# Six att buffers instead of four between the product and the transpose of stick-breaking attention

### What is the reference?

```python
def stick_breaking_block(q_blk, k_pre, v_pre, q_start):
    z = jnp.einsum("bqhd,bkhd->bhqk", q_blk, k_pre) * scale
    mask = s[None, :] < t[:, None]
    sp = jnp.where(mask, jax.nn.softplus(z), 0.0)
    r = lax.cumsum(sp, axis=3, reverse=True)
    a = jnp.exp(jnp.where(mask, z - r, -jnp.inf))
    return jnp.einsum("bhqk,bkhd->bqhd", a, v_pre)
...
    p = rms_norm(h, pre_mix_g[l]) @ w_in[l]          # conv inputs, q, k, v, two gates
    y_conv = conformer_conv(p_glu, dw_w[l], dw_b[l], conv_ln_g[l], conv_ln_b[l], w_conv_out[l])
    y_attn = stick_breaking_attention(q, k, v).reshape(B, L, ATTN_W) @ w_attn_out[l]
    mix = (g_conv * y_conv + g_attn * y_attn) @ w_o[l]
    h = h + rms_norm(mix, post_mix_g[l])
    u = rms_norm(h, pre_ffn_g[l])
    a, b = jnp.split(u @ w_ffn_in[l], 2, axis=-1)
    h = h + rms_norm((jax.nn.silu(a) * b) @ w_ffn_out[l], post_ffn_g[l])
```

### What does the change do?

`att` gets two more buffers of 2048 bytes, in the place of the persistent region where `sqj5` lies, which only the feed-forward stage writes; `sqj5` keeps its own 2048 bytes there. The product, the transpose and PE's wait go round six buffers and six semaphores instead of four.

```diff
-    sqj5 = sb("sqj5", [128, D], BF16, o); o += 2048
+    att45 = [sb("att%d" % i, [128, 1024], BF16, o + 2048 * (i - 4)) for i in (4, 5)]
+    sqj5 = sb("sqj5", [128, D], BF16, o); o += 4096
...
-    att = [sb("att%d" % i, [128, 1024], BF16, o + 2048 * i) for i in range(4)]; o += 8192
+    att = [sb("att%d" % i, [128, 1024], BF16, o + 2048 * i) for i in range(4)] + att45; o += 8192
...
-        s_att = [sem("att%d" % i) for i in range(4)]
+        s_att = [sem("att%d" % i) for i in range(6)]
...
-            k = c - (4 * fc + g)
+            k = 4 * (c - (4 * fc + g))
...
-            for i in range(4):
-                pe.wait_ge(s_att[i], 16 * (k + 1))
+            for i in range(k, k + 4):
+                pe.wait_ge(s_att[i % 6], 16 * (i // 6 + 1))
...
-                    mm = pe.matmul(ob[64 * hh:64 * hh + 64, q0:512], v[:, 4 * ck + kt + 1, 64 * hh:64 * hh + 64], attT[k % 2][:, kt, hh, q0:512],
+                    mm = pe.matmul(ob[64 * hh:64 * hh + 64, q0:512], v[:, 4 * ck + kt + 1, 64 * hh:64 * hh + 64], attT[k // 4 % 2][:, kt, hh, q0:512],
...
-                        if k >= 4:
-                            dve.wait_ge(s_att[k % 4], 16 * (k // 4))
-                        dve.tensor_tensor(out=att[k % 4][:, 0:2 * w].rearrange("p (t h k) -> p h t k", h=2, k=128),
+                        if k >= 6:
+                            dve.wait_ge(s_att[k % 6], 16 * (k // 6))
+                        dve.tensor_tensor(out=att[k % 6][:, 0:2 * w].rearrange("p (t h k) -> p h t k", h=2, k=128),
...
-                                           in_=att[k % 4][:, 0:2 * w]).then_inc(s_att[k % 4], 16)
+                                           in_=att[k % 6][:, 0:2 * w]).then_inc(s_att[k % 6], 16)
```

### What did one profiled run look like?

One profiled execution on the slowest core, in us unless ns is written; L12 is line 12 of the kernel. 1 busy time (PEld: TensorE's weight loads), 2 busy tenths in 40 slices (PEclk: granted clock), 3 DMA queues, 4 the chain that ended last, 5 costly groups with the idle time before them and its releaser, 6 DMA issues.

```text
span 1924.9 us, 31413 instructions; the slowest of 8 cores (1901.0 to 1924.9 us)
## 1 busy us (share of the span) xinstructions
PE 1512.6 (79%) x9926; PEld 679.9 (35%) x10056; DVE 1176.7 (61%) x1500; ACT 1003.0 (52%) x1541; POOL 232.3 (12%) x331
## 2 busy tenths in 40 slices
PE   3898788778888788855332269999599999999998
PEld 2434234233333333431110024444244444444443
DVE  3498699898998989987779733333333223242222
ACT  5676567676766667777787611111344234253211
POOL 3101011101010110011232301110011000000000
PEclk9777789898988899975555579999799999999999
DMA  8887969677879587677777874423668163343231
GB/s 175 102 111 126 99 112 119 106 123 110 121 108 123 94 116 117 113 156 147 156 157 129 180 103 44 44 23 66 208 178 238 71 235 132 129 178 111 108 110 44
DMA packets 425744, 236.79 MB, mean 123 GB/s; under 512 B 375520, under 2 KB 400224, under 8 KB 417904
## 3 DMA queue, kind: packets, MB, share of 16 engines
q0 software_dynamic: 121840, 134.76, 34.1%
q1 hardware_dynamic: 303744, 100.02, 29.3%
HBM read 179.53 MB, written 34.60 MB: 111 GB/s over the span
## 4 chain that ended last, share of the span: by engine, by line
PE 45%; DVE 19%; issue 11%; DMA 10%; ACT 7%; SPq 6%; DVEq 1%; POOL 1%; ACTq 0%; POOLq 0%
PE pp L1196 15%; DVE left L887 15%; PE pp L1012 11%; PE pp L1208 8%; DMA attT<-att 5%; SPq L938 4%; PE pp L533 3%; DMA ls<-yc_d 2%; DVE att L908 2%; SPq L927 2%; PE pp L1170 2%; ACT nt L807 1%; PE pp L784 1%; DMA wsl<-wffin_bf 1%; ACT tk L810 1%
## 5 line engine op out<-in xcount | busy, mean ns | idle before, releaser
L887 DVE TENSOR_TENSOR_SCAN left<-nt,left 128x513 bf16<-128x513 f32 x384 | 478.6, 1288 | 4.9 <-ACT nt L807 4.5
L810 ACT ACTIVATE tk<-pp 128x1024 bf16<-128x1024 f32 (+2 forms) x320 | 287.8, 900 | 207.0 <-DVE att L908 205.5
L807 ACT ACTIVATE nt<-pp 128x1024 f32<-128x1024 f32 (+2 forms) x320 | 289.2, 904 | 63.2 <-PE pp L756 35.3
L1196 PE MATMUL pp<-u2T,wsl 128*128 128x512 bf16 x1378 | 308.8, 381 | 13.4 <-DVE hT L1318 6.5
L752 PE MATMUL pp<-kp,qp 64*128 64x512 bf16 (+3 forms) x640 | 132.6, 408 | 146.8 <-ACT tk L810 129.0
L908 DVE TENSOR_TENSOR att<-tk,left 128x1024 bf16<-128x1024 bf16 (+2 forms) x320 | 202.8, 634 | 67.2 <-DMA attT<-att 67.0
L887 DVE TENSOR_TENSOR_SCAN left<-nt 128x129 bf16<-128x129 f32 (+3 forms) x256 | 197.2, 813 | 35.5 <-ACT nt L807 35.3
L1196 PEld LDWEIGHTS pp<-u2T,wsl 128*128 128x128 bf16 x1408 | 137.0, 98 | 180.3 <-issue 20.6
L1318 DVE TENSOR_TENSOR hT<-pp,sl 128x512 bf16<-128x512 f32 x88 | 60.2, 690 | 226.1 <-PE pp L1196 218.5
L533 PE MATMUL pp<-uT,wsl 128*128 128x512 bf16 (+1 forms) x615 | 144.4, 368 | 16.2 <-ACT yst L568 6.8
L1208 PE MATMUL pp<-wfo,hT 128*128 128x512 bf16 x690 | 151.8, 379 | 5.7 <-DVE hT L1318 5.0
(11 more groups left out here) (116 smaller groups left out, 1673.0 us busy)
## 6 DMA issues: line engine op xcount, KB each, us to landing
wsl<-wffin_bf POOLq DMA_DIRECT2D x44, 1024.0 KB, 5.6
wsl<-wo_bf POOLq DMA_DIRECT2D x16, 1024.0 KB, 6.3
wffin_bf<-w_ffn_in POOLq DMA_DIRECT2D x22, 512.0 KB, 7.8
xt<-x SPq DMA_DIRECT2D x16, 512.0 KB, 5.7
yc_d<-yst POOLq DMA_DIRECT2D x32, 256.0 KB, 3.3
ls<-yc_d POOLq DMA_DIRECT2D x32, 256.0 KB, 3.6
la<-yc_d POOLq DMA_DIRECT2D x32, 256.0 KB, 6.1
h<-x SPq DMA_DIRECT2D x16, 512.0 KB, 6.6
```

The costliest lines, as they stand in the source:

```text
L807: act.activation(out=nt[k % 3][:, :, 512 - w:512], in_=z[:, :, 512 - w:512], func=AF.Sigmoid, scale=-0.125).then_inc(s_nt, 2)
L810: act.activation(out=tk[k % 3][:, :, 512 - w:512], in_=z[:, :, 512 - w:512], func=AF.Sigmoid, scale=0.125).then_inc(s_tk, 1)
L887: dve.tensor_tensor_scan(out=left[:, par, i, hh, 513 - w:514][:, ::-1], data0=nt[k % 3][:, hh, 512 - w:513][:, ::-1], data1=nt[k % 3][:, h ...
L1196: mm = pe.matmul(bank(2 * r + k), w[:, kc, 256 * k + fi * 128:256 * k + (fi + 1) * 128], u2T[g % 2][:, kc, :], start=kc == 0, stop=kc == K ...
```

### How fast was the old version?

| what | value |
|---|---|
| time, median of 3 runs | 1926.46 us (1923.97 to 1933.58) |
| the profiled execution's own time | 1926.42 us |
| span of its slowest core (core 4) | 1924.9 us; the cores 1901.0 to 1924.9 us |
| busy over the span | PE 1512.6, DVE 1176.7, ACT 1003.0, POOL 232.3 us |
| 150 to 850 us (700 us) | DVE 640.38, PE 566.57, ACT 482.84 us busy; PE clock 0.89, DMA share 0.78 |
| 850 to 1080 us (230 us) | DVE 187.97, ACT 177.12, PE 84.29 us busy; PE clock 0.55 |
| 1080 to 1131 us (51 us) | DVE 28.48, ACT 17.97, PE 11.94 us busy |
| first matmul of the mixing | at about 1131 us |

### Faster or slower?

Run time went down by 0.98%.

The kernel became faster: the ratio of its time to the time before is 0.9902, with a 95% interval from 0.9874 to 0.9929, which is about 19 us of 1930. The profiled execution took 1908.26 us, against 1926.42 us before. Runs in which a die's cores took longer at a lower granted clock are left out of every ratio, time and mean here.

A forecast was written before the change was run, and what follows sets the result against it. The prediction took the DVE to set the attention's pace. Of its 52.4 us of buffer waits, less PE's 23.6, two thirds of the remaining 28.8 counted: 19 us, from 1926 to 1908 us, between 1892 and 1924.

The forecast's parts named there:

- the DVE's wait for a free `att` buffer: Attention, before each DVE product: the change removes waits of this kind, 52.4 us in 19 stalls from 60 to 1100 us.
- Two more buffers, worth 6.4 us, cover all the stalls, the longest being 6.0 us: DVE's products in the attention: two more units, about 6.4 us, exceed the longest stall, 6.0 us; the mean is 2.8 us.
- A backlog of the transposes' queue is made good later: Attention's transpose queue: it catches up after a backlog, since on most units it waits for the DVE; no separate size given.
- Where PE waits too, the DVE's wait turns into one for `nt`: Attention: PE's 23.6 us of waits are subtracted from the DVE's 52.4; two thirds of the remaining 28.8 count, 19 us.
- The DVE's waits at the end of the attention are without value: From 1080 us: the DVE's 14.6 us of waits cost nothing beside the 25.9 us for which PE then waits.
- The stages behind the attention are untouched: Everything after the attention: the change does nothing there; no size given.
- The way to the slower side: Attention: backlog outlasts two units, PE's wait grows as the DVE's shrinks, denser traffic lengthens transposes; 1930 us; slower: chance 0.04.

### Why was the prediction right?

The prediction was a gain from 1926 to 1908 us. The kernel came to 0.9902 (0.9874 to 0.9929) of the time before, and the profiled execution to 1908.26 us. The direction, the size and the main mechanism held, but one term of the sum was reasoned wrongly and another was too large, and it is partly luck that the total fits.

**The main cause** is the DVE's wait for a free `att` buffer. The DVE paces the attention, and with four `att` buffers it stood 45.3 us a core (mean of the 8, from 60 to 1035 us) before a product because the transpose of four units earlier had not landed; with six it stood 13.2 us, and the attention ended 15.7 us earlier. That it is this wait, and nothing else in the change, is shown by the kernel that kept the six buffers with their addresses and semaphores and only waited at the old distance of four units: the waits were 49.7 us and the time 0.9966 (0.992 to 1.0012) of the kernel before.

**Two more buffers, worth 6.4 us, cover all the stalls, the longest being 6.0 us: mostly right.** The waits fell by 71%, not wholly. The 6.0 us was the longest of core 4 alone; on the other cores stalls went up to 9.5 us, and after the change some of up to 9.0 us remained. And the prediction counted a unit as 3.2 us, while those at a pair's start, where 35 of the 45.3 us lay, are shorter: on core 4 four products came within 5.7 us, and with six buffers the seventh product of that pair still waited 3.62 us.

**A backlog of the transposes' queue is made good later: right.** The queue has time left. In the attention of the kernel before it stood 359 us on core 4 waiting for the DVE's products, so lateness comes in bursts and much of what a buffer bridges stays won. One source of such bursts is shown and a second is likely. Leaving out eight small copies that the same queue issues at each pair's start took the waits with four buffers from 45.3 to 26.1 us. Moving the loads of the next pair's weights away from that place as well took them to 15.2 us, on another chip. What the two buffers brought followed what they took away: with the copies and loads as they were, without the copies, and with the loads moved too, they cut these waits by 32.1, 24.2 and 12.7 us, and the mixing behind the attention began 15.7, 11.8 and 6.5 us earlier, half of it each time.

**Where PE waits too, the DVE's wait turns into one for `nt`, so 52.4 - 23.6 = 28.8 us, of which two thirds: the step that failed.** The 19 us that it gave were met, but not in this way. It took PE's wait as fixed and as lost to the gain. PE's wait doubled, from 21.1 to 43.7 us, which fits a PE that now comes earlier to the same late transposes; yet the DVE's wait for `nt` grew by only 9.4 us, as PE is not what paces this stage. PE's waits are thus no measure of what is lost. Having PE multiply two units later cut them from 43.7 to 13.9 us, and the mixing still started at the same 1105.9 us. The two `attT` buffers were then held longer and the transposes issued later: the queue waited 200 us for PE on core 4 instead of 30, and the DVE's own waits for the transposes rose from 13.2 to 22.1 us and, for `attmT`, from 6.1 to 16.9.

**What the prediction did not see** is the buffer that the change left single. The meta tokens' product waits for the transpose of its own `attm`, on the same late queue: 0.3 us before, 6.1 after. The measured sum is -32.1 + 9.4 + 5.8 = -16.9 us, and the mixing started 15.7 us earlier.

**Luck in the size.** The sum was made for core 4. It let all 52.4 us of the DVE's waits go and gave back 33 of them. Measured there, 36.4 us went and 15.4 us came back in the waits for `nt` and `attmT`, so both were too large and partly cancel. The span of core 4 shrank by 23.5 us, the mean of the cores by 16.3 us, and the time, that of the slowest core, which is another one now, by about 19 us.

**The DVE's waits at the end of the attention are without value: as predicted in what PE does.** There the DVE's waits on core 4 fell from 14.6 to 8.2 us, and PE's, which release the mixing, stayed at 25.9 and 25.2 us. **The stages behind the attention are untouched: right**, with 792.9 us from the start of the mixing to the end before and 792.3 after.

**The way to the slower side**, in which PE's wait grows by what the DVE's shrinks and the time ends at 1930 us, did not come about. PE's wait did grow by 22.6 us, two thirds of what the DVE's shrank, but it cost the DVE little.

### What carries over to other kernels?

When the pacing engine waits for a buffer that a queue frees late only now and then, and that queue has idle time otherwise, count the gain of more buffers as the waits that fit into the added depth, less what comes back as other waits of the same engine. Don't subtract the wait of an engine that has slack; it will grow without costing as much. Look at every other buffer that the same queue frees: one left at its old depth becomes the next wait. And before adding buffers, look at what holds the queue in the place of the stalls: here, without eight tiny copies and with three loads moved, 30 of the 45 us of waits were gone before any buffer was added.

### What did the runs show of the hardware?

The eight copies `Vz<-vp` of 2 KB each held the SP queue for 4.9 to 6.9 us on core 4 of the kernel before, the time of four to five and a half transposes at their median of 1.23 us. One of them held it for 0.51 to 1.75 us, 0.59 us in the median, beside 4.3 us from issue to landing. The Trainium skill, "DMA: Bandwidth & Descriptors", in "Issuing engines are not separate DMA queues", says that starting DMAs from several engines saves only the sequencer's time of starting them, which is usually small beside the DMA. For one copy this trace agrees, 0.59 beside 4.3 us. But eight of them in a row ahead of a transpose are not small: 19 us of the pacing engine's waits went when they were left out.

The transposes also seem to land late when other queues' loads run beside them. On core 4 of the kernel before, their median from issue to landing was 3.5 us and the longest 22.1 us, and the kernel with three loads of 256 KB moved away from a pair's start had 11 us less of the DVE's waits (the two kernels ran on different chips). The same page of the Trainium skill, in "Queues, rings and completion order", says that each DMA engine takes its queues in turn, packet by packet. The waits agree with it, but no run here looked at single packets.
